# Two entry norms by half rows, transposes begun in the preceding pair, and wide products grouped ahead of narrow ones

**Profile.** How to read it: one execution, slowest core, us unless ns; L and a number is a source line. 1 busy time by engine, 2 the same in 40 slices (tenths; PEclk the granted TensorE clock), 3 DMA queues, 4 the chain that set the end, 5 groups by cost and what they waited for, 6 DMA issues and landing times.

```text
span 1104.5 us, 14044 instructions
## 1 busy us (share of the span) xinstructions
PE 1083.1 (98%) x5862; PEld 929.7 (84%) x5862; DVE 727.1 (66%) x769; ACT 522.5 (47%) x591; POOL 64.5 (6%) x116
## 2 busy tenths in 40 slices
PE   6999999999999999999999999999999998999998
PEld 4989898898888888998888888887888876888887
DVE  4656565567778676666646877768666477564654
ACT  5555554454444445434545453444564464453441
POOL 2200000000000000000001000001201010000000
PEclk9999999999999999999999999999999999999999
DMA  9835454456685755554545778574334363655531
GB/s 362 339 131 172 152 201 161 172 187 233 259 337 209 303 186 210 173 189 161 223 153 200 285 259 332 215 299 154 146 126 171 130 248 115 228 191 190 190 115 39
DMA packets 32351, 224.95 MB, mean 204 GB/s; under 512 B 3748, under 2 KB 4064, under 8 KB 7584
## 3 DMA queue, kind: packets, MB, share of 16 engines
q1 hardware_dynamic: 26640, 188.03, 46.5%
q0 software_dynamic: 5120, 34.85, 8.9%
q10 hardware_dynamic: 528, 1.16, 0.3%
HBM read 222.95 MB, written 1.08 MB: 203 GB/s over the span
## 4 chain that ended last, share of the span: by engine, by line
PE 94%; DVE 3%; issue 1%; ACT 1%; POOL 1%; DMA 0%; DVEq 0%; ACTq 0%; POOLq 0%
PE ps L525 47%; PE ps L509 19%; PE ps L484 10%; PE ps L511 10%; PE ps L786 1%; PE ps L765 1%; PE ps L585 1%; PE ps L939 0%; PE ps L985 0%; DVE lo L1593 0%; DMA h<-in_x 0%; DVE h L1652 0%; DVE lo L1601 0%; PE ps L918 0%; PE ps L775 0%
## 5 line engine op out<-in xcount | busy, mean ns | idle before, releaser
L1601 DVE TENSOR_TENSOR lo<-raw,hi 128x2048 fp32r<-128x2048 f32 x163 | 372.9, 2290 | 175.8 <-ACT hi L1105 175.5
L1105 ACT ACTIVATE hi<-raw 128x2048 fp32r<-128x2048 f32 x163 | 311.8, 1915 | 263.0 <-PE ps L525 148.8
L509 PE MATMUL ps<-xt,hi 128*128 128x512 f32 x896 | 318.0, 399 | 0.0
L511 PE MATMUL ps<-xt,lo 128*128 128x256 f32 x896 | 251.3, 280 | 0.0
L525 PE MATMUL ps<-hi,yt_hi 128*128 128x512 f32 x544 | 213.7, 393 | 1.0 <-DVE yt_lo L2187 1.0
L525 PE MATMUL ps<-lo,yt_hi 128*128 128x512 f32 x544 | 211.9, 389 | 0.0
L525 PE MATMUL ps<-hi,yt_lo 128*128 128x512 f32 x544 | 211.8, 389 | 0.0
L509 PEld LDWEIGHTS ps<-xt,hi 128*128 128x128 f32 x896 | 168.4, 188 | 41.0
L511 PEld LDWEIGHTS ps<-xt,lo 128*128 128x128 f32 x896 | 169.3, 189 | 0.6
L525 PE MATMUL ps<-hi,xt 128*128 128x512 f32 x384 | 130.5, 405 | 4.4 <-issue 3.1
L525 PEld LDWEIGHTS ps<-hi,yt_hi 128*128 128x128 f32 x544 | 102.2, 188 | 22.4 <-issue 1.3
(11 more groups left out here) (257 smaller groups left out, 1054.4 us busy)
## 6 DMA issues: line engine op xcount, KB each, us to landing
raw<-in_weights SPq DMA_DIRECT2D x176, 1024.0 KB, 4.9
work<-in_w_ada POOLq DMA_DIRECT2D x16, 1536.0 KB, 7.6
work<-in_gains POOLq DMA_DIRECT2D x6, 512.0 KB, 4.1
work<-mod_rows POOLq DMA_DIRECT2D x6, 512.0 KB, 5.9
h<-in_x SPq DMA_DIRECT2D x2, 512.0 KB, 6.1
work<-in_gains ACTq DMA_DIRECT2D x2, 512.0 KB, 7.0
work<-in_mem POOLq DMA_DIRECT2D x2, 512.0 KB, 8.6
work<-in_pool SPq DMA_DIRECT2D x1, 1024.0 KB, 14.9
```

The source lines that it names most:

```text
L509: pe.matmul(o, hi[:, slot, k, js], flat(x[2][:, c]), start=(c == 0), stop=False, skip_group_check=True)
L511: mm = pe.matmul(o[:, 0:S], lo[:, slot, k, js], x[0][:, c, :], start=False, stop=(c == KC - 1), skip_group_check=True)
L1105: act.activation(hi[:, p % RING], raw[:, p % RING], ACT.Copy).then_inc(hi_ready, 1)
L1601: dve.tensor_tensor(lo[:, p % RING], raw[:, p % RING], hi[:, p % RING].bitcast(F32), ALU.subtract)\
```

**Starting point.**

- time, median of 3 (lowest, highest): 1108.06 us (1106.37, 1108.35)
- profiled execution, its time / its span: 1106.43 us / 1104.5 us
- busy in the span: TensorE / VectorE / ScalarE / GpSimd: 98% / 66% / 47% / 6%
- mean granted clock of TensorE: 0.999
- wide products of `unit_m` (L509), number: 896
- narrow products of `unit_m` (L511), number: 896
- VectorE, residual of one weight half (L1601), mean: 2290 ns
- TensorE at the entry of the MLP: further idle stretches, ended by issue, DVE xt L1678, issue: 0.86, 0.44, 0.29 us

**Computes.**

```python
def _rms(x):
    x32 = x.astype(jnp.float32)
    return x32 * lax.rsqrt(jnp.mean(x32 * x32, axis=-1, keepdims=True) + EPS)
...
x = rms_norm(h, final_norm_g)                      # end of the first block
...
h = (_rms(x) * (1.0 + scale_m) + shift_m)          # entry of the mixer
proj = jnp.einsum('bsd,de->bse', h, w_in[l])
...
x = x + gate_m * jnp.einsum('bse,ed->bsd', mixed, w_out[l])
h = (_rms(x) * (1.0 + scale_f) + shift_f)          # entry of the MLP
u = jnp.square(jax.nn.relu(jnp.einsum('bsd,df->bsf', h, w_mlp_in[l])))
x = x + gate_f * jnp.einsum('bsf,fd->bsd', u, w_mlp_out[l])
```

**Patch.** In `unit_m` the four wide products of a half and column block are issued first, and then the four narrow ones, where they alternated. In `unit_x` the first product waits for the hi part of the transposed tile alone, the lo part is waited for ahead of the third. At the two entries of the second block, scaling, rows and signals go by half rows of 512, the means are computed by VectorE with GpSimd left with the power, and the transposes of tile 0 are put ahead of the last three products of the preceding pair (for mix2 they followed the pair, for mlp2 they stood ahead of its last six products). Those of tile 1 come later in the following unit: for mix2 at its second tile (they stood in the middle of the first), for mlp2 one step, three products, later. The second half of the next unit's weights is split in two pieces. The gated residual at mlp2 is split in two functions, and the order of ScalarE's squares is changed.

```diff
-    FINAL_SQ = [("h", 0, 0), ("h", 0, 1), ("g", 0, 0), ("g", 0, 1), ("h", 1, 0), ("g", 1, 0), ("h", 1, 1), ("g", 1, 1)]
+    FINAL_SQ = [("h", 0, 0), ("g", 0, 0), ("h", 0, 1), ("g", 0, 1), ("h", 1, 0), ("g", 1, 0), ("h", 1, 1), ("g", 1, 1)]
...
+                    js = slice(j * P, (j + 1) * P)
                     for k in range(HC):
-                        c = b * HC + k
-                        js = slice(j * P, (j + 1) * P)
-                        pe.matmul(o, hi[:, slot, k, js], flat(x[2][:, c]), start=(c == 0), stop=False,
-                                  skip_group_check=True)
-                        mm = pe.matmul(o[:, 0:S], lo[:, slot, k, js], x[0][:, c, :], start=False,
-                                       stop=(c == KC - 1), skip_group_check=True)
+                        pe.matmul(o, hi[:, slot, k, js], flat(x[2][:, b * HC + k]), start=(b == 0 and k == 0),
+                                  stop=False, skip_group_check=True)
+                    for k in range(HC):
+                        mm = pe.matmul(o[:, 0:S], lo[:, slot, k, js], x[0][:, b * HC + k, :], start=False,
+                                       stop=(b == 1 and k == HC - 1), skip_group_check=True)
                     if b == 1 and j < 3:
                         filled_by(mm, ("u", u, j))
                 used(mm, u, b, ("u", u, 3) if b else None)
 
...
+                    if lower is not None and k == 0 and i == 2:
+                        pe.wait_ge(*lower)
...
-                        pe.wait_ge(*read((norm, t, b)))
+                        pe.wait_ge(*turned_hi.at((norm, t, b)))
                     if b == 0:
                         claim(banks[t], ("u", u, t))
-                    mm = tile_half(u, b, x, t, banks[t], b == 0, b == 1, hooks, (t, b))
+                    mm = tile_half(u, b, x, t, banks[t], b == 0, b == 1, hooks, (t, b),
+                                   None if norm is None else read((norm, t, b)))
                     if t == 0 and b == 1:
...
+        def transposes_by_half(n, t):
+
+            for j in range(2):
+                pe.wait_ge(*rows_ready.at((n, t, j)))
+                o = claim(turn_bank(t, j), (n, t, j))
+                for k in range(HC):
+                    c = j * HC + k
+                    mm = pe.transpose(o[:, k * P:(k + 1) * P], hn[:, t, c * P:(c + 1) * P], ident[:, :])
+                filled_by(mm, (n, t, j))
...
-                    transposes_late = {(0, 1, 2): lambda: transposes(n, 1), (1, 1): lambda: hidden_turned(0)}
+                    second = ({(0, 1, 3): lambda: transposes_by_half(n, 1)} if m == 2 else
+                              {(0, 1, 2): lambda: transposes(n, 1)})
+                    transposes_late = {**second, (1, 1): lambda: hidden_turned(0)}
...
+        mlp(1, "mlp1", by_tile=True, late={(1, 1, 1, 3): lambda: transposes_by_half("mix2", 0)})
+        unit_x(UNIT["fk"], XT, (0, 1), "mix2", {(1, 0): lambda: transposes_by_half("mix2", 1)})
...
-              pair_late: lambda: transposes("mlp2", 0)})
+              (1, 1, 1, 3): lambda: transposes_by_half("mlp2", 0)})
...
+        def hi_in_pieces(p, name):
+
+            assert p == halves[0]
+            halves[0] += 1
+            act.wait_ge(landed[p % RING], 16 * (p // RING + 1))
+            act.wait_ge(half_used, p - RING + 1)
+            act.activation(hi[:, p % RING, 0:2], raw[:, p % RING, 0:2], ACT.Copy).then_inc(*hi_piece.up(name))
+            act.activation(hi[:, p % RING, 2:4], raw[:, p % RING, 2:4], ACT.Copy).then_inc(hi_ready, 1)
...
+            if n == "mlp2":
+                turned_hi_parts(n, 0, xt_hi)
+                residual_squares(n, u, 1)
+            else:
+                act.wait_ge(*read(("u", u, 1)))
+                sum_squares(n, 1, 0, h[:, 1, :])
+                turned_hi_parts(n, 0, xt_hi)
+                act.wait_ge(*read(("u", u + 1, 1)))
+                sum_squares(n, 1, 1, h[:, 1, :])
             refill(u, 1)
...
-        refill(u + 1, 0)
-        for x in FINAL_SQ[0:7]:
+        hi_in_pieces(POS[(UNIT["fk"], 1)], "fk")
+        for x in FINAL_SQ[0:5]:
             final_squares(*x)
-        turned_hi_part("mix2", 0, 0, xt_hi)
-        final_squares(*FINAL_SQ[7])
-        turned_hi_part("mix2", 0, 1, xt_hi)
+        turned_hi_parts("mix2", 0, xt_hi)
+        for x in FINAL_SQ[5:8]:
...
+        def lo_piece(p, ks, name):
+
+            assert p == halves[0]
+            if ks[1] < HC:
+                dve.wait_ge(*hi_piece.at(name))
+            else:
+                dve.wait_ge(hi_ready, p + HC)
+                halves[0] += 1
+            k = slice(*ks)
+            ins = dve.tensor_tensor(lo[:, p % RING, k], raw[:, p % RING, k], hi[:, p % RING, k].bitcast(F32),
+                                    ALU.subtract)
+            if ks[1] < HC:
+                step(ins, wait=False)
+            else:
+                ins.then_inc(lo_ready, 1)
...
+        def boundary_mlp2(u):
+
+            p = POS[(UNIT["mlp2"], 1)]
+
+            def gated_in(t, n):
+                gate_residual(u, n, t, gate_m_row, "out2")
+
+            def added(t, n):
+                add_gated(u, n, t, "out2")
+
+            def scaled(t, b):
+                blk = slice(b * NB, (b + 1) * NB)
+                dve.wait_ge(*read(("u", u + b, t)))
+                dve.tensor_tensor(hn[:, t, blk], h[:, t, blk], scale_f_row[:, blk], ALU.mult)\
+                    .then_inc(*mlp2_scaled.up((t, b)))
+
+            def mean(t):
+                c = stat_tiles.index(("mlp2", t))
+                dve.wait_ge(*squares.at(("mlp2", t, 1)))
+                dve.tensor_scalar(stat[:, 2 * c:2 * c + 1], stat[:, 2 * c:2 * c + 1], stat[:, 2 * c + 1:2 * c + 2], EPS,
+                                  ALU.add, ALU.add).then_inc(*mlp2_mean.up(t))
+
+            def rows(t, b):
+                c = stat_tiles.index(("mlp2", t))
+                blk = slice(b * NB, (b + 1) * NB)
+                dve.wait_ge(*mlp2_scaled.at((t, b)))
+                dve.wait_ge(*rstd_done.at(("mlp2", t)))
+                dve.scalar_tensor_tensor(hn[:, t, blk], hn[:, t, blk], rstd[:, c:c + 1], shift_f_row[:, blk],
+                                         ALU.mult, ALU.add).then_inc(*rows_ready.up(("mlp2", t, b)))
+
+            refill(u, 0)
+            lo_piece(p, (0, 2), "mlp2")
+            lo_piece(p, (2, 4), "mlp2")
+            for b in range(2):
+                gated_in(0, b)
+                added(0, b)
+                scaled(0, b)
+            mean(0)
+            gated_in(1, 0)
+            rows(0, 0)
+            rows(0, 1)
+            added(1, 0)
+            turned_lo_part("mlp2", 0, 0, xt_lo, xt_hi)
+            gated_in(1, 1)
+            turned_lo_part("mlp2", 0, 1, xt_lo, xt_hi)
+            added(1, 1)
+            scaled(1, 0)
+            scaled(1, 1)
+            mean(1)
+            rows(1, 0)
+            rows(1, 1)
...
+                if (m, j) == (1, 3):
+                    lo_piece(POS[(UNIT["fk"], 1)], (0, 2), "fk")
+                else:
+                    refill(u + 3, 0)
...
+        def gained_scaled(t, b):
+
+            blk = slice(b * NB, (b + 1) * NB)
+            dve.wait_ge(*hg_ready.at((t, b)))
+            dve.tensor_tensor(hn[:, t, blk], hgn[:, t, blk], scale_row[:, blk], ALU.mult).then_inc(*hs_ready.up((t, b)))
+
+        def final_means(t):
+
+            v1, v2 = fin[:, 4 * t:4 * t + 1], fin[:, 4 * t + 2:4 * t + 3]
+            dve.wait_ge(*fin_sq.at(("g", t, 1)))
+            dve.tensor_scalar(v1, v1, fin[:, 4 * t + 1:4 * t + 2], EPS, ALU.add, ALU.add).then_inc(*fin_step.up(("v1", t)))
+            dve.wait_ge(*fin_step.at(("v1", t)))
+            dve.tensor_scalar(v2, v1, EPS, v2, ALU.mult, ALU.add).then_inc(*fin_step.up(("a", t)))
+            dve.wait_ge(*fin_step.at(("a", t)))
+            dve.tensor_tensor(v2, v2, fin[:, 4 * t + 3:4 * t + 4], ALU.add).then_inc(*fin_step.up(("v2", t)))
+
+        def mix2_rows(t, b):
+
+            blk = slice(b * NB, (b + 1) * NB)
+            dve.wait_ge(*hs_ready.at((t, b)))
             dve.wait_ge(*fin_r.at(("2", t)))
-            for b in range(2):
-                blk = slice(b * NB, (b + 1) * NB)
-                dve.scalar_tensor_tensor(hn[:, t, blk], hn[:, t, blk], rstd[:, 16 + t:17 + t], shift_row[:, blk],
-                                         ALU.mult, ALU.add).then_inc(*xn_ready.up((t, b)))
+            dve.scalar_tensor_tensor(hn[:, t, blk], hn[:, t, blk], rstd[:, 16 + t:17 + t], shift_row[:, blk],
+                                     ALU.mult, ALU.add).then_inc(*rows_ready.up(("mix2", t, b)))
 
         u = UNIT["mlp1"] + 14
         dve.wait_ge(loaded["gain_final"], 16)
         dve.wait_ge(loaded["scale_m"], 16)
         dve.wait_ge(loaded["shift_m"], 16)
-        for b in range(2):
-            add_residual(u, b, 0)
-            gained(0, b)
-        gained_scaled(0)
+        add_residual(u, 0, 0)
+        gained(0, 0)
+        lo_piece(POS[(UNIT["fk"], 1)], (2, 4), "fk")
+        add_residual(u, 1, 0)
+        gained(0, 1)
```

(129 more changed lines are left out.)

**Predicted.** TensorE, busy for 98% of the span, was taken as the bound. From 1108.1 us, 4.2 (grouping), 0.3 (mixer entry) and 2.2 (MLP entry) were subtracted, giving 1101.4 us; range 1098.0 to 1105.5.

**Effect.** Faster: a run takes 0.57% less time than it did.

| | before | after |
|---|---|---|
| time, median of six runs each (lowest, highest) | 1108.20 us (1106.37, 1108.46) | 1101.47 us (1101.40, 1101.55) |
| profiled execution, its time / its span | 1106.43 / 1104.5 us | 1101.49 / 1099.6 us |
| mean granted clock of TensorE in it | 0.999 | 1.0 |

The ratio after to before is 0.9943, 95% interval 0.9931 to 0.9956: faster by 6.7 us in the median. The two profiled executions differ by 4.9 us only, since that of before is one of its quicker executions. Both numbers have to be explained.

The account below looks back on a forecast made before the run.

Parts of the forecast that it names:

- TensorE bounds the kernel.: Whole kernel: TensorE is busy for 98% of the span, so only product spacing and its few gaps can move the end.
- Grouping removes 4.2 us.: Four wide, then four narrow products: a group of eight costs 1.394 us instead of 1.412; 224 groups remove 4.2 us.
- The mixer's unit starts earlier by 2.5 us: Mixer entry: unit starts some 2.5 us earlier, but VectorE's 2.29 us residual delays the second tile's lower halves; 0.3 us kept.
- The MLP's entry removes 4 us of gaps: MLP entry: first rows come in time, ending 4 us of gaps; residual stalls second tile 1 to 1.5 us; net 2.2 us.
- No term for the later wait elsewhere, nor for the clock.: The sum has terms only for the grouping (4.2 us), the mixer's entry (0.3 us) and the MLP's entry (2.2 us).
- The rival: Grouping gives nothing; at both entries exposed residual plus transposes inside the pair cost 1.5 us more each: 1111 us; slower 0.04.

**Why the prediction was right in its total and not in its parts.**

The prediction was 1101.4 us and 1101.47 us was measured. That the total met is luck: one term was more than twice too large, and two things that it had no term for, with a third term somewhat too small, made up for it.

The main cause of the measured outcome is that TensorE, busy for 98% of the time, lost fewer and shorter gaps at the norms of the second block, above all at the entry of the last MLP: there its idle stretches went from 1.80, 0.86, 0.44 and 0.29 us to one of 1.00 us, and the next unit starts 2.55 us earlier than what had been gained ahead of it. Executions of before whose granted clock stays up take about 1106.6 us, and the changed kernel 1101.5: 5.1 us. They divide as follows, by the positions of the same products in the traces:

- The entry of the MLP gives 2.55 us: 2.05 us when it is put alone into the kernel before (2.0 us by the times), and 0.5 us from the later wait for the lower part.
- The order of the products gives 1.6 us put in alone and 1.8 us taken out alone.
- The later wait at the last MLP norm of the first block gives 0.5 us.
- The mixer's entry gives 0.4 us. It needs the later wait: with that undone the new entry gains nothing on the old one.

The later wait, undone everywhere, costs 1.4 to 1.6 us; it is the 0.5 at the first block and 0.4 and 0.5 at the two entries.

The remaining 1.6 us of the 6.7 in the median go with TensorE's clock. In 31 further executions of the kernel before, eight had a mean granted clock of 0.999 (1106.6 to 1107.2 us), nineteen 0.998 (1107.9 to 1108.6) and four 0.997 (1109.5 to 1110.3). The six of the changed kernel have 0.999 or 1.0. A value of 0.999 need not cost anything: the profile of before has it from a fall at 1102.6 us, behind the last product, which starts at 1100.2. Two profiles with 0.998, of the kernel before with the new MLP entry alone and of the changed kernel without the grouping, show a half-clock stretch of 3.4 us at the mixer's entry. Executions with 0.998 are in the median 1.3 to 1.6 us longer than the quicker ones of the same kernel; with only the mixer's entry as before it was 1.0 us, and the two kinds nearly touch. No execution of before with 0.998 was profiled, so that its fall lies in the same place is inferred from the kernel with the new MLP entry, whose mixer entry is the old one. None of the six executions of the changed kernel had such a stretch; when only the later wait was undone, which lengthens the second tile's gaps by about 0.8 and 0.5 us, four of six had a mean of 0.998 again. That shorter gaps are the reason is supported by this and not proved: the order of the products alone, which leaves the waits as they were, had only five of eleven at 0.998.

Step by step:

- *TensorE bounds the kernel.* Held: what was saved in its gaps arrived at the end.
- *Grouping removes 4.2 us.* That grouping saves time was right, the size was not: 1.6 to 1.9 us. The failed step is the price of a wide product (512 columns) behind a wide one, taken as 0.227 us from the products of `pair`, where the weights are the streamed operand; in `unit_m` the activations are streamed, and there it measured 0.2336 us. With 0.118 us behind narrow ones (256 columns), a group of eight takes 1.403 us, not 1.394. A price read from another call was carried over, and its error of 7 ns, three times in a group, is 21 ns where the whole forecast gain of a group was 18 ns.
- *The mixer's unit starts earlier by 2.5 us, and most comes back at the second tile behind the 2.29 us residual; 0.3 us kept.* Held: it starts 2.6 us earlier, waits 1.53 us there, loses 0.5 us more at the second tile's transposes, and keeps 0.4 us. With the lower halves ahead of that residual the kernel took 1100.04 us, and the gap closed to 0.37 us between two starts.
- *The MLP's entry removes 4 us of gaps and gives 2.2 us net, with a stall of 1 to 1.5 us at the second tile.* Held: 2.55 us, and 1.16 us of stall. The four idle figures of before add up to 3.4 us; the 4 us are right as lost distance from start to start (4.03 us). Of the 2.55 us, 0.5 come from the later wait, which the prediction used as a condition at the mixer and gave no price anywhere.
- *No term for the later wait elsewhere, nor for the clock.* These are the omissions. The sum started from a median of 1108.1 us while its terms were read from a trace of 1106.43 us. That 1.6 us were in the median and not in the trace was plain from the two numbers and was not asked about. The trace of before has its clock at full from 17 us until the last product is done, so no row of it in the stretches that change could price this.

The rival, nothing from the grouping and more lost at both entries than gained, did not occur: the transposes within the mixer's pair cost some 0.5 us more than their work (they start 0.2 us late and take 1.07 us to the next product, against 0.79 us at the MLP), those within the MLP's pair nothing.

**What to carry to other kernels.**

Read the cost of an instruction sequence from the same call and operand roles as the one that is changed; when the gain is a few nanoseconds each, the neighbouring call's spacing is not good enough. When an engine's order is moved to start work earlier, follow the other engine's queue to the next thing it must deliver: here a weight residual ahead of the second tile's lower halves took most of the mixer's gain back, and putting it behind gave 1.4 us. And when the profiled execution and the median differ by more than the spread of the runs, find out what the others do before summing, since their share can be another in the changed kernel: 23 of 31 executions lay above the lowest level before, and none of six after.

**What the runs showed of the hardware.**

TensorE's granted clock can be at half, 1.2 of 2.4 GHz, for 3.4 us amid otherwise full load, right behind a gap. In one profile TensorE had done eight transposes with idle stretches of 0.53 and 1.95 us on either side, in the other eight transposes and two products and then waited 1.37 us. In the traces the stretch costs 1.3 and about 1.5 us. It does not follow from the gap alone: the kernel before has idle stretches of 0.52 and 1.95 us around the same transposes, and the changed kernel the same wait of 1.37 us, and their profiled executions kept the full clock. The Trainium skill, "TensorE: Matmul & The Clock Gate", section "What's actually happening", states that the window over which the hardware watches activity runs freely and does not start anew with the kernel, and that the point of a transition varies for that reason. That the same gap is followed by the lower clock in some executions only agrees with it; no run here tests the schedule itself.

The share of executions with the lower clock is not explained kernel by kernel: it was nine of eleven with the new MLP entry alone, five of eleven with the grouping alone, two of five with only the mixer's entry old, four of six with only the later wait undone, one of five without the grouping, and none of six and five in the changed kernel and in the one with the residual moved. With so few runs the order of these shares is open; what stands out is 23 of 31 before and none of eleven in the last two. Whether the old entry of the MLP causes such stretches too was not seen in a profile; the four executions of before at 0.997, about 1.5 us above the 0.998 ones, suggest two stretches in one execution.

Wide products behind wide ones take 233.6 ns from start to start in `unit_m`, where activations are streamed, and 227 ns in `pair`, where weights are. Whether the streamed operand is the reason was not tried.
